# A hybrid attention and recurrence layer: DMA transposes, convolution taps on VectorE, gate product and residual sum on GpSimd

### Which function is being tuned?

```python
def hybrid_layer(x, c, ...):                       # x (16, 2048, 1024) float32
    shift, scale, gate = split(silu(c) @ w_ada + b_ada)
    h = rms_norm(x, norm_g) * (1 + scale) + shift
    xl, gl, q, k, v, ga = split(h @ w_in)          # six parts of 512 columns
    xl = causal_depthwise_conv(xl, conv_w, conv_b) # 4 taps over time, per channel
    y_lru = rg_lru(xl, ...) * silu(gl)             # block-diagonal gates, linear recurrence
    q, k = rms_norm per head; 8 heads of 64
    y_att = moba_attention(q, k, v) * silu(ga)     # own causal 256-block + top-3 past blocks
    y = concat([y_lru, y_att]) @ w_out
    return x + gate * y
```

### What does the change do?

Tiles 2 to 7 (`NPE = 2`) are transposed by DMA into a now doubled `HT`, then modulated in place by VectorE (`mo`); tiles 0 and 1 stay on TensorE. The convolution's last tap is ScalarE's scale when it reads PSUM, the other three are VectorE operations on `XL`. The product with attention's gate (`fy`) and the residual's sum (`ou`) go to GpSimd through tiles of their own, `FO` and `GO`, in place of the shared `OT`; the attention output is transposed by DMA. SP gets an order of its own, all five orders are new strings, the diagonal weights `DW` are no longer loaded, and the gate's part of `w_ada` is loaded into parts of `KV` instead of `WO`. `HN` shrinks from four to two buffers, `YA` gets two.

```diff
+NPE = 2
-    DW = sb("DW", [128, 16, 128], BF16)
-    OT = sb("OT", [128, 512], F32)
+    GO = sb("GO", [128, 2, 512], F32)
+    FO = sb("FO", [128, 2, 256], F32)
...
+    def ht_ready(w, n, pair):
+        if n < NPE:
+            w.wait_ge(d_w, wn("tr", n, pair * 2))
+            w.wait_ge(d_w, wn("tr", n, pair * 2 + 1))
+        else:
+            w.wait_ge(d_ht, (n, 1))
...
     def pe(e):
-            elif k == "cv":
-                for jj in range(4):
-                    o = e.matmul(wb(st)[:, :], DW[:, i * 4 + jj, :], XL[:, i % 2, jj:jj + 512], start=(jj == 0), stop=(jj == 3))
-            elif k == "yt":
-                        o = e.transpose(w16(st)[:, hp * 256 + qt * 128:hp * 256 + (qt + 1) * 128], Y[:, hp, qt, :], IDENT)
...
     def act(e):
             elif k == "cv":
-                e.activation(LS[i % 2]["XC"], wb(st)[:, :], AF.Identity, bias=PAR[:, P_CONVB + i:P_CONVB + i + 1]) \
+                e.activation(LS[i % 2]["XC"], W[m % 3][:, :], AF.Identity, bias=PAR[:, P_CONVB + i:P_CONVB + i + 1],
+                             scale=PAR[:, P_CONVW + i * 4 + 3:P_CONVW + i * 4 + 4]) \
-            elif k == "yt":
-                e.activation(YA[:].rearrange("p h n -> p (h n)"), w16(st)[:, :], AF.Copy).then_inc(a_w.sem, a_w.tick(m))
...
     def dve(e):
+            elif k == "mo":
+                for u in range(4):
+                    w.wait_ge(ld_h[u], (n, u))
+                for kt in range(i * 4, i * 4 + 4):
+                    h = HT[:, n % 2, kt, :]
+                    o = e.tensor_scalar(h, h, AMOD[:, kt, n // 4:n // 4 + 1], ADAF[:, kt, n // 4:n // 4 + 1], ALU.mult, ALU.add)
+                o.then_inc(d_ht.sem, d_ht.tick((n, i)))
+            elif k in ("c2", "c1", "cv"):
+                t = {"c2": 2, "c1": 1, "cv": 0}[k]
...
+                e.scalar_tensor_tensor(XC, XL[:, i % 2, t:t + 512], PAR[:, P_CONVW + i * 4 + t:P_CONVW + i * 4 + t + 1], XC,
+                                       ALU.mult, ALU.add).then_inc(d_lru.sem, d_lru.tick(("t%d" % t, n, i)))
             elif k == "fin":
-                e.tensor_tensor(OT[:, 0:256].rearrange("p (a d) -> p a d", d=64), ov[:, :, 0:64], bcast(rd, [[1, 4], [0, 64]]),
+                w.wait_ge(g_y, H - 2)
+                e.tensor_tensor(FO[:, H % 2, :].rearrange("p (a d) -> p a d", d=64), ov[:, :, 0:64], bcast(rd, [[1, 4], [0, 64]]),
                                 ALU.mult).then_inc(d_ob.sem, d_ob.tick(H))
-                e.tensor_tensor(Y[:, hp, :, :], OT[:, 0:256].rearrange("p (q d) -> p q d", q=2),
             elif k == "ou":
-                e.tensor_tensor(OT[:], wb(st)[:, :], GATE[:, nh * 512:(nh + 1) * 512], ALU.mult).then_inc(d_w.sem, d_w.tick(m))
-                e.tensor_tensor(xr, OT[:], xr, ALU.add).then_inc(d_ot.sem, d_ot.tick((B, i)))
+                w.wait_ge(g_ot, (B, i - 2) if i >= 2 else (B - 1, i + 2))
+                e.tensor_tensor(GO[:, nh, :], wb(st)[:, :], GATE[:, nh * 512:(nh + 1) * 512], ALU.mult).then_inc(d_w.sem, d_w.tick(m))
...
     def pool(e):
+            elif k == "ou":
+                e.tensor_tensor(xr, GO[:, nh, :], xr, ALU.add).then_inc(g_ot.sem, g_ot.tick((B, i)))
+            elif k == "fy":
+                w.wait_ge(d_ob, H)
+                w.wait_ge(ld_y[hp], B - 1)
+                e.tensor_tensor(Y[:, hp, :, :], FO[:, H % 2, :].rearrange("p (q d) -> p q d", q=2),
+                                GA[:, (B % 2) * 2:(B % 2) * 2 + 2, hp * 128:(hp + 1) * 128], ALU.mult) \
+                    .then_inc(g_y.sem, g_y.tick(H))
...
     def sp(e):
+        for st in sp_plan:
+            elif k == "ht":
+                w.wait_ge(d_hn, (n, i))
+                for z in ("zq", "zk", "zx", "zl"):
+                    w.wait_ge(p_w, wn(z, n - 2, 3))
+                e.dma_start_transpose(out=HT[:, n % 2, :, i * 128:(i + 1) * 128], in_=HN[:, i % 2, :]) \
+                    .then_inc(ld_h[i].sem, ld_h[i].tick((n, i)))
+            elif k == "yd":
+                w.wait_ge(g_y, i)
+                w.wait_ge(p_w, wn("ou", B - 2, 3))
+                e.dma_start_transpose(out=YA[:, B % 2, hp, :].rearrange("p (a q) -> p a q", a=2),
+                                      in_=Y[:, hp, :, :].rearrange("p a q -> p (a q)")).then_inc(ld_y[hp].sem, ld_y[hp].tick(B))
```

More of the change, by code:

```diff
@@ new lines @@
+POOL_ORDER = (
+    "aaaafbcbcbcbcbcbcbcadeagddbcdaadggfbcgbcdabgbcddgbcacbchgaghbcahddhegbcgdhhgdhbcabcbcbdcghbcdbcbacbcgddaghgghadh"
+    "hdbgcgdbchadbcggbchdbhbaccdbcgbcdghdagghhadhhdghdhhghgdbcgadgdagbchhbcdhbcgbchadbgcbcabcdddghadgbchgbdbcbcacggdh"
+    "hgdbcdbacbchghgdadgbchhdgabdchhggbcdbacbcbdgcbgbccadbcdhhhgagdhhgddbchggdbcbhchdbcbcdggbcbcgbdcghdhghhdgdhdhhgdh"
+    "hgdhgddgghhgdghhhhhh")
+SP_ORDER = (
+    "afacaaeaccacecabbcacbbacddececcabcbddfeacadebbeccaccdcacecdcabebdecccadabbdeedccccbdeaceadeccbabcbadbdeaccccfaeb"
+    "bacdccabecdebdacaecccdccbaecbbdeccdedcdceccecddcceeccdeccdecdecccdededd")
@@ L125, in rows @@
     qk = [("qk", H, g) for H in range(64) for g in range(G0[H], G0[H + 1])]
-    yt = [("yt", 0, B) for B in range(16)]
     ou = [("ou", B, x) for B in range(16) for x in range(4)]
-    pe = [ada, row("tr"), zqk, row("zv"), row("zg"), row("zx"), row("zl"), ss, bc, row("cv"), row("gr"), row("gi"), sel,
-          mt, qk, [("pv", H, g) for k, H, g in qk], yt, ou, gate]
+    tr = row("tr", us[:NPE * 4])
+    pe = [ada, tr, zqk, row("zv"), row("zg"), row("zx"), row("zl"), ss, bc, row("gr"), row("gi"), sel,
+          mt, qk, [("pv", H, g) for k, H, g in qk], ou, gate]
     act = [row("xl"), zqk, row("zv"), row("zg"), row("zx"), row("zl"), row("cv"), row("gr"), row("gi"), row("gx"),
-           [("sq", n, p) for n in range(NT) for p in range(2)], mt, yt, qk]
-    dve = [ada, row("xl"), row("xn"), row("tr"), zqk, ss, bc, [("km", n, i) for n, i in q_ if i >= 4], row("zx"), row("zl"),
-           row("zg"), row("cv"), row("gi"), row("s1"), row("s2"), row("s3"), sel,
+           [("sq", n, p) for n in range(NT) for p in range(2)], mt, qk]
+    dve = [ada, row("xl"), row("xn"), tr, [("mo", n, p) for n in range(NPE, NT) for p in range(2)], zqk, ss, bc, [("km", n, i) for n, i in q_ if i >= 4], row("zx"), row("zl"),
+           row("zg"), row("c2"), row("c1"), row("cv"), row("gi"), row("s1"), row("s2"), row("s3"), sel,
            [("fin", 0, H) for H in range(64)], ou, gate]
-    pool = [row("xl"), ss, row("rx", q_), [("tri", H, G0[H + 1] - 1) for H in range(64)], [("ones", 0, 0), ("wo", 0, 0)]]
-    return pe, act, dve, pool
+    pool = [row("xl"), ss, row("rx", q_), [("tri", H, G0[H + 1] - 1) for H in range(64)], [("ones", 0, 0), ("ones", 0, 1)], [("wg", 0, 0), ("wo", 0, 0)],
+            [("fy", 0, H) for H in range(64)], ou]
+    sp = [row("xd", us[4:]), row("ht", us[NPE * 4:]), [("yd", 0, H) for H in range(64)], [("st", B, a) for B in range(16) for a in range(2)],
+          [("rl", B, a) for B in range(16) for a in range(2)], [("gl", 0, x) for x in range(3)]]
+    return pe, act, dve, pool, sp
 def orders():
     out = []
-    for order, row in zip((PE_ORDER, ACT_ORDER, DVE_ORDER, POOL_ORDER), rows()):
+    for order, row in zip((PE_ORDER, ACT_ORDER, DVE_ORDER, POOL_ORDER, SP_ORDER), rows()):
         at, plan = [0] * len(row), []
@@ L218, in build_program @@
     WADA = KV[:, 0:16384].rearrange("p (k n) -> p k n", k=8)
-    WADG = WO
-    CST = OT[:, 0:258]
+    WADG = [KV[:, (4096 if kt < 4 else 8256) + kt * 1024:(4096 if kt < 4 else 8256) + kt * 1024 + 1024] for kt in range(8)]
+    CST = G1[:, 0:258]
     X3 = PT[:].rearrange("p a n -> p (a n)").bitcast(F32)
@@ L255, in build_program @@
     ld_x = [sig("ld_x%d" % i, 16) for i in range(4)]
+    ld_h = [sig("ld_h%d" % i, 16) for i in range(4)]
+    ld_y = [sig("ld_y%d" % i, 16) for i in range(4)]
     st_out = [sig("st_out%d" % i, 16) for i in range(2)]
@@ L258, in build_program @@
     a_par, a_w, a_sq, a_lru, a_ex = (sig("a_" + k) for k in ("par", "w", "sq", "lru", "ex"))
[L259 to L269, removed]
+    d_con, d_par, d_w, d_vv, d_hn, d_ht, d_km, d_lru, d_sel, d_ob, d_y, d_ot = (
+        sig("d_" + k) for k in ("con", "par", "w", "vv", "hn", "ht", "km", "lru", "sel", "ob", "y", "ot"))
+    g_rstd, g_rsc, g_rs, g_tri, g_con, g_y, g_ot = (sig("g_" + k) for k in ("rstd", "rsc", "rs", "tri", "con", "y", "ot"))
+    every = [ld_par, ld_con, ld_wbd, ld_adg, ld_wo, ld_gate, st_g1, p_w, p_qk, p_pv, a_par, a_w, a_sq, a_lru,
+             a_ex, d_con, d_par, d_w, d_vv, d_hn, d_ht, d_km, d_lru, d_sel, d_ob, d_y, d_ot, g_rstd, g_rsc,
+             g_rs, g_tri, g_con, g_y, g_ot] + ld_ada + ld_v + ld_wi + ld_x + ld_h + ld_y + st_out
+    pe_plan, act_plan, dve_plan, pool_plan, sp_plan = orders()
+    on_w = ("ada", "tr", "zq", "zk", "zv", "zg", "zx", "zl", "gr", "gi", "ss", "bc", "sel", "mt", "ou",
+            "gate")
     wnum = {}
@@ L359, in pe @@
                         o = e.transpose(w16(st)[:, kk * 256 + u * 128:kk * 256 + u * 128 + 128],
-                                        HN[:, pair * 2 + u, (half * 4 + kk) * 128:(half * 4 + kk + 1) * 128], IDENT)
```

(117 more changed lines are left out.)

173 lines of the change are left out of this document (59 added, 114 removed).

### What did one profiled run look like?

One profiled execution on the slowest core, in us unless ns is written; L12 is line 12 of the kernel. 1 busy time (PEld: TensorE's weight loads), 2 busy tenths in 40 slices (PEclk: granted clock), 3 DMA queues, 4 the chain that ended last, 5 costly groups with the idle time before them and its releaser, 6 DMA issues.

```text
span 829.6 us, 20607 instructions; the slowest of 8 cores (825.7 to 829.6 us)
## 1 busy us (share of the span) xinstructions
PE 758.0 (91%) x7056; PEld 404.2 (49%) x7056; DVE 545.1 (66%) x1204; ACT 595.5 (72%) x781; POOL 275.8 (33%) x261
## 2 busy tenths in 40 slices
PE   0277899999999999999999999999999999999895
PEld 0233344545555555555555554545555555555452
DVE  0226587688877867667466788777778767546343
ACT  2113658766878787889899756778778797989970
POOL 9008124523650245211123445503651145111000
PEclk9999999999999999999999999999999999999997
DMA  8999914541203112231101313231203011120212
GB/s 176 174 200 176 132 52 86 119 153 53 78 27 128 27 50 80 75 106 53 53 26 45 110 31 114 87 128 53 77 27 103 27 53 53 30 74 27 78 41 113
DMA packets 24486, 68.33 MB, mean 82 GB/s; under 512 B 2241, under 2 KB 8513, under 8 KB 24386
## 3 DMA queue, kind: packets, MB, share of 16 engines
q1 hardware_dynamic: 14402, 51.55, 18.4%
q0 software_dynamic: 9984, 15.47, 12.8%
HBM read 65.70 MB, written 16.78 MB: 99 GB/s over the span
## 4 chain that ended last, share of the span: by engine, by line
PE 81%; DMA 6%; ACT 4%; DVE 3%; issue 3%; POOL 2%; another core or an unknown queue 0%; DVEq 0%; ACTq 0%; SPq 0%; POOLq 0%
PE W L367 24%; PE W L507 13%; PE W L392 11%; PE OB L487 9%; PE S L460 8%; DMA WI<-w_in 5%; PE S L466 4%; PE W L411 3%; ACT PT L595 2%; PE W L403 2%; PE W L359 2%; PE W L416 2%; PE W L422 1%; PE W L398 1%; PE W L496 1%
## 5 line engine op out<-in xcount | busy, mean ns | idle before, releaser
L367 PE MATMUL W<-HT,WI 128*128 128x512 bf16 x1024 | 240.6, 381 | 8.3 <-DMA WI<-w_in 6.3
L595 ACT ACTIVATE PT<-S 128x1024 bf16<-128x1024 f32 x224 | 222.5, 1023 | 29.1 <-PE S L466 19.1
L868 POOL TENSOR_TENSOR PT<-PT,CB 128x512 bf16<-128x512 bf16 x64 | 80.7, 1262 | 305.3 <-ACT PT L591 305.3
L856 POOL TENSOR_TENSOR RSC<-SM 128x8 bf16<-128x8 f32 x64 | 114.6, 1792 | 117.1 <-DVE SM L661 116.9
L367 PEld LDWEIGHTS W<-HT,WI 128*128 128x128 bf16 x1024 | 94.7, 98 | 114.3 <-issue 16.2
L487 PEld LDWEIGHTS OB<-KV,PT 128*128 128x128 bf16 x2176 | 90.4, 97 | 54.4 <-issue 31.4
L487 PE MATMUL OB<-KV,PT 128*128 128x65 bf16 x2176 | 108.5, 193 | 6.3 <-ACT PT L595 2.7
L392 PE MATMUL W<-WI,HT 128*128 128x512 bf16 x480 | 113.0, 379 | 0.2 <-ACT KV L536 0.2
L460 PE MATMUL S<-QR,KV 64*128 64x256 bf16 (+1 forms) x1152 | 101.0, 266 | 3.3 <-ACT PT L595 3.3
L656 DVE COPY TMP<-W 128x512 f32<-128x512 f32 x64 | 44.0, 689 | 43.1 <-ACT SQ L530 37.3
L507 PE MATMUL W<-WO,YL 128*128 128x512 bf16 x256 | 67.4, 387 | 1.5 <-ACT YA L582 1.3
(11 more groups left out here) (113 smaller groups left out, 1059.9 us busy)
## 6 DMA issues: line engine op xcount, KB each, us to landing
X<-x SPq DMA_DIRECT2D x63, 512.0 KB, 3.9
out<-X SPq DMA_DIRECT2D x32, 512.0 KB, 2.7
WI<-w_in POOLq DMA_DIRECT2D x5, 1024.0 KB, 58.0
KV<-w_ada POOLq DMA_DIRECT2D x8, 512.0 KB, 24.4
WO<-w_ada POOLq DMA_DIRECT2D x8, 256.0 KB, 78.7
WO<-w_out POOLq DMA_DIRECT2D x1, 2048.0 KB, 17.7
WI<-w_in POOLq DMA_DIRECT2D x8, 128.0 KB, 34.3
PT<-x SPq DMA_DIRECT2D x1, 512.0 KB, 23.3
```

Source lines behind the costliest of these rows:

```text
L367: o = e.matmul(wb(st)[:, :], WI[:, kt, ft * 128:(ft + 1) * 128], HT[:, kt, :], start=(kt == 0), stop=(kt == 7))
L595: e.activation(PT[:, g % 2, :], S[g % 2][:, :], AF.Exp).then_inc(a_ex.sem, a_ex.tick(g))
L856: e.tensor_tensor(RSC[:, c:c + 8], sm(S_SSQS + c, S_SSQS + c + 8), bcast(sm(S_NHALF), [[0, 8]]), ALU.pow).then_inc(g_rsc.sem, g_rsc.tick(( ...
L868: e.tensor_tensor(p, p, bcast(TRI, [[0, 2], [0, 2], [1, 128]]), ALU.mult).then_inc(g_tri.sem, g_tri.tick(H))
```

### How fast was the old version?

| | before |
|---|---|
| median of 3 runs | 831.42 us (830.87 to 831.68) |
| profiled execution: time / span of its slowest core | 831.22 us / 829.6 us |
| TensorE matmul busy | 758.0 us (91%) |
| ScalarE busy | 595.5 us (72%) |
| VectorE busy | 545.1 us (66%) |
| GpSimd busy | 275.8 us (33%) |
| share of the chain that ended last: TensorE / DMA / ScalarE / VectorE / GpSimd | 81% / 6% / 4% / 3% / 2% |

### What was expected?

The prediction took TensorE as the mid-run limit (99.4 of 100 us) and ScalarE's exponentials from 700 us. Removing 27.5 + 11.0 + 7.2 = 45.7 us from 831 us, less 3 us not returned, gave 788 us, range 773 to 808.

### Faster or slower?

The kernel now needs 1.5% less time.

The changed kernel takes 819.44 us (median of 3, 817.96 to 820.15) against 831.42 us before: ratio 0.9854, 95% interval 0.9831 to 0.9877, 12 us faster. The forecast was 788 us. All ratios here are taken from executions in the chip's fast state; a few others, at 885 to 917 us with a lower clock on one die, are left out.

What follows compares the result with a forecast made beforehand.

Steps and rivals of the forecast that it cites:

- the 45.7 us of work taken away: TensorE work removed on the chain of waits: convolutions 27.5 us, input transposes 11.0, attention-output transpositions 7.2.
- their pieces lie on the chain, and the queue behind them is full, so I count nearly all of it: On TensorE, nearly all of the 45.7 us of removed convolutions and transposes was counted as time saved.
- What is added lands on engines with room: VectorE gains 96 taps and modulation but stays near 530 us; GpSimd gains about 120 us, to about 400 busy.
- The forecast of 530 us for VectorE: VectorE's busy time: 71 us of taps and perhaps 20 of modulating added, 46.7 us and most old modulation lost.
- took 3 us off for it and the tail together: After 700 us ScalarE limits, so convolutions there return less; last block passes GpSimd and a DMA: 3 us for both.
- the 2 to 3 us estimated: At the end, the last block's chain through GpSimd and a DMA takes 2 to 3 us more than the old.
- the rival: SP's shared queue: slow transposes stall TensorE's projections, 1.5 us at 40 rounds, adding 60 us, about 845; chance of slower 0.09.

### Why the prediction had the direction right and the size wrong

**The main cause.** The kernel is 12 us faster because TensorE has less to do: busy 758.0 us before, 718.4 after on a core with complete records (core 7). With 27.5 us of matmuls put back in the convolution's stead the changed kernel rose by 2.44% of the old time, 20 us, and was slower than the old kernel (ratio 1.0098). The forecast was a gain of 43 us, nearly all of the 45.7 us of work taken away. It is not that much faster because TensorE waits more: its idle time rose from 71.6 to 94.4 us. Of the 39.6 us of busy time it was freed of, 22.8 came back as waits, which leaves 16.8 us on that core.

**The last 5 us are lost on the slowest core.** On cores 0 to 3 TensorE's granted clock fell to 1.2 of 2.4 GHz for 3 to 7 us at about 515 us, which it did on no core before; they ended at 814.8 to 817.8 us, cores 4 to 7 at 809.6 to 812.8 us. The time is that of the slowest core, 0, with 7 us at the lower clock: an estimate from this is 3.5 us of TensorE work put off. The forecast had no such term, and no run changed the clock alone.

**The step that failed** is "their pieces lie on the chain, and the queue behind them is full, so I count nearly all of it": the forecast took the length of the removed pieces on the chain of waits for the time that their removal saves. The pieces were sized roughly right (45.7 us forecast, 39.6 less busy), but a share of the chain is not the price of taking it away. In the old kernel, with 30 us of the same TensorE work left out, its order kept and nothing added, the time fell by 11 us only, and TensorE's idle time rose by 15.4 us. TensorE held 81% of the chain there, which does not say how far behind the next engine is. Work added to TensorE in the changed kernel cost most of its length (20 of 27.5 us; 24.0 to 28.8 us on the four cores whose clock stayed up in both kernels), work taken from it in the old kernel returned a third (11 of 30, or of 23.0 us less busy time about half). That fits fixed lists in which several engines run close to each other, so that the next one takes over as soon as TensorE gets shorter; no other order was tried, so this reason is argued and not shown.

**"What is added lands on engines with room" failed too.** The forecast had judged VectorE and GpSimd by what they do in the whole run. Shares of busy time over the span hid the dense stages: VectorE is 86 us busy in the second 100 us and 88 between 500 and 600, against 80 and 79 before, and just there TensorE's idle time grew by 8.7 and 3.1 us. With the taps cut to 16 columns the changed kernel took 6 us less, with GpSimd's two new operations cut short 11 us less, with small plain DMAs for the transposes 4 us less, with all three 14 us less (the three overlap). So taking the added work out returns 14 of the missing 34 us (45.7 us of TensorE work less 12.1 us of gain), and of the single cuts GpSimd's returns the most. One reason is that its work lengthens VectorE's: VectorE's busy time fell from 558 to 526 us when GpSimd's operations were short. The forecast of 530 us for VectorE had no term for this; a tap, forecast at 738 ns, took 841, and 784 with GpSimd's operations short.

**ScalarE is the next engine behind.** With the exponentials halved from the 25th step on, which the change does not touch, the changed kernel took 11 us less; with the added work short as well, 24 us less, to a ratio of 0.9569. Whether halving them would give as much in the old kernel was not run. The forecast knew that ScalarE limits the end, and took 3 us off for it and the tail together (in the row it read for this TensorE was still the fuller engine, 57.8 of 60 us against 53.8 on ScalarE). That term was too small: TensorE's idle time after 700 us rose from 15.0 to 20.2 us, and was 14.4 with the exponentials halved. The tail alone, from the last division to the end, grew from 18.0 to 20.8 us, in line with the 2 to 3 us estimated.

**What the rival said.** The strongest way to slower, 60 us of stalls behind transposes in SP's queue, was not what happened: small plain DMAs in their place saved 4 us in all, and on core 7 TensorE waited for them twice, 3.3 us together.

**What stays open.** 10 of the 34 us do not come back even with the added work short and the exponentials halved (0.9569 of 831.4 us is 795.6, and 831.4 less 45.7 is 785.7). In size they match the first 200 us: TensorE is idle 2.1 us longer in the first 100 and 8.7 in the second. The 10.8 us of idle time in the second 100 us stayed at 9.5 to 10.8 whether the taps, GpSimd's work, the transposes or all of them were cut, and at 10.3 with TensorE's work put back; in the old order, with less work on TensorE, it was 4.9 us. VectorE's load there fell from 86 to 75 us with all of them cut, so that does not set it. ScalarE's was 67 to 70 us there in all of them, since the halved exponentials come later, and is untested. The waits are short ones for VectorE, GpSimd and ScalarE (3.9, 3.5 and 3.3 us), none longer than 1.7 us. That points to the fixed lists of steps, in which each engine waits for the next; it was argued from the waits and not shown, since no other order was tried. Nor were `HN`'s two buffers or the new loads of `w_ada` tried alone.

### What carries over to other kernels?

Before counting removed work at its full length, take a part of it out of the old kernel, add nothing, and time that: here 30 us gave 11, which for 45.7 us would have forecast a gain of 17 instead of 43 us (measured: 12). A busy share near 99% on one engine says what is the limit now, not how far the next one is; look at the densest stage of each engine that receives work, and price an operation moved to GpSimd with what it does to VectorE as well. When the time does not follow, compare busy and idle time of the limiting engine in the two traces: here 40 us less work and 23 us more waiting.

### What did the runs show of the hardware?

GpSimd's elementwise work slows VectorE. With GpSimd's sums and products in the kernel the recurrence's product (two inputs in SBUF) took 855 ns, with them short 792, before the change 737; the in-place modulation of 128x512 bf16 took 576 and 464 ns. Small plain DMAs in place of the transposes left the product at 856 ns, so those are not the reason. Short taps alone, with GpSimd's work in place, brought it to 804, so it also matters what runs beside what; the 55 ns between 792 and 737 stay open. The Trainium skill, GPSIMD Engine Reference, section "8. Key points", says that GpSimd shares its SBUF interfaces with VectorE and contends with instructions that have two SBUF inputs or run in a two-port mode; the trace agrees for the first kind (855 against 792 ns). Whether the modulation, with its one input, runs in a two-port mode no run here shows. The residual sum itself takes 1348 ns on GpSimd and took 730 on VectorE, 1.85 times as long; the Trainium skill, GPSIMD Engine Reference, section "4.1 Engine selection", says about twice for two inputs, and the trace agrees.

A DMA transpose takes the issuing queue longer than a plain DMA: 1172 ns (median) for a YA transpose of 64 KB, against 470 ns for the plain DMA of 4 KB in its place and 384 for a load of 512 KB of x, so it is not a matter of bytes. A transpose of 128x1024 bf16 landed after 4.2 us, a load of x, twice the bytes, after 5.1. The Trainium skill, Advanced Engine Details and Errata, section "X-Bar Transpose (TRN2)", says that transposes are as fast as regular DMAs; at these sizes the issue time differs, and there the measurement decides. Their rate in a long stream was not measured here.

On four of the eight cores of the changed kernel the granted clock fell to the lower level, 1.2 of 2.4 GHz, for 3 to 7 us at about 515 us, which it did on none before. On core 0 the stretches are:

```profile
505.00:510.00 5.00, 4.39 (x51) 2.49 (x51) 4.48 (x8) 4.20 (x7) 5.00 (x4) 1.00 0.63 69
510.00:515.00 5.00, 3.92 (x26) 1.70 (x23) 3.83 (x6) 1.81 (x2) 3.96 (x4) 1.00 1.00 275
515.00:522.00 7.00, 5.03 (x25) 2.41 (x27) 4.40 (x10) 4.94 (x10) 2.79 (x2) 0.56 0.11 24
...
517.00:518.00 1.00, 1.00 (x10) 0.48 (x8) 0.83 (x4) 1.00 (x2) 0.39 (x1) 0.50 0.00 0
```

On core 0 TensorE was busy 8.3 of the 10 us before the fall, 9.6 of 10 in the same stretch of the kernel before. On cores 1 to 3, where the clock fell as well, it was busy 7.0 to 7.3 us of these 10, on cores 4 to 7, which kept it, 8.1 to 8.2; core 0 ended 5.0 us after core 7 (817.8 and 812.8 us). Between 100 and 780 us, with the convolution's matmuls put back, the clock fell on no core; in each of the other seven experiments, all with the smaller TensorE work, it fell on one to four cores. So new idle time can cost a second time, through the clock; that it was the idle time that brought the clock down is argued from these rows, and core 0, as busy as the cores that kept it, shows that they do not settle it.
